# Order of weight splits, additions to x and scaled rows in a one-core decoder trunk

**Profiler page.** The page is one execution under the profiler, slowest core; times in us unless marked ns, Lnnn a source line. Parts: engine busy times, 40 slices in busy tenths (PEclk is TensorE's granted clock), DMA queues, the critical chain, the costliest instruction groups (busy, mean ns, idle before and its releaser), DMA issues.

```text
span 2394.7 us, 44104 instructions
## 1 busy us (share of the span) xinstructions
PE 2325.5 (97%) x19160; PEld 2285.4 (95%) x19160; DVE 1338.7 (56%) x1310; ACT 885.6 (37%) x729; POOL 164.5 (7%) x179
## 2 busy tenths in 40 slices
PE   7999998999999999999999988989999999999998
PEld 6999997999999999999999976979999999999998
DVE  7578556655445554455655672675554455544554
ACT  6433344433333333333453342543333333333332
POOL 0000212100000000000201023230000000000003
PEclk9999999999999999999999998999999999999999
DMA  6655764455555555555555465545555555555553
GB/s 239 199 189 175 230 204 166 158 177 180 184 178 176 181 181 181 176 179 182 184 167 193 156 203 185 186 162 176 175 178 184 182 175 177 182 184 176 176 181 119
DMA packets 376209, 433.22 MB, mean 181 GB/s; under 512 B 7936, under 2 KB 344144, under 8 KB 375582
## 3 DMA queue, kind: packets, MB, share of 16 engines
q1 hardware_dynamic: 365838, 397.50, 50.6%
q0 software_dynamic: 9552, 33.68, 4.0%
q10 hardware_dynamic: 720, 0.58, 0.1%
HBM read 426.21 MB, written 6.45 MB: 181 GB/s over the span
## 4 chain that ended last, share of the span: by engine, by line
PE 89%; DVE 5%; DMA 3%; ACT 2%; DVEq 1%; issue 0%; POOL 0%; SPq 0%; ACTq 0%
PE acc L724 28%; PE acc L726 28%; PE acc L725 28%; DVE wlo L1200 2%; ACT whi L436 1%; DVE xs L1249 1%; DMA raw<-in_pool_w_out 1%; PE acc L823 1%; DMA xs_flat<-in_cache_win_v 0%; PE acc L802 0%; DMA raw<-in_ffn_w_gate 0%; DMA raw<-in_mem_w_k 0%; DMA raw<-in_dil_w_o 0%; PE acc L803 0%; PE acc L804 0%
## 5 line engine op out<-in xcount | busy, mean ns | idle before, releaser
L1200 DVE TENSOR_TENSOR wlo<-raw,whi 128x2048 fp32r<-128x2048 f32 x372 | 856.2, 2304 | 569.1 <-ACT whi L436 548.0
L724 PE MATMUL acc<-xs,whi 128*128 128x264 f32 (+1 forms) x3776 | 1081.6, 286 | 7.2 <-DVE x L1255 4.5
L726 PE MATMUL acc<-xs,wlo 128*128 128x264 f32 (+1 forms) x3776 | 1073.6, 284 | 0.0
L725 PE MATMUL acc<-xs,whi 128*128 128x264 f32 (+1 forms) x3776 | 1072.8, 284 | 0.0
L436 ACT ACTIVATE whi<-raw 128x2048 fp32r<-128x2048 f32 x372 | 710.6, 1913 | 924.4 <-DMA raw<-in_ffn_w_up 327.8
L724 PEld LDWEIGHTS acc<-xs,whi 128*128 128x128 f32 x3776 | 709.9, 188 | 8.5 <-DVE x L1255 5.2
L726 PEld LDWEIGHTS acc<-xs,wlo 128*128 128x128 f32 x3776 | 713.8, 189 | 0.0
L725 PEld LDWEIGHTS acc<-xs,whi 128*128 128x128 f32 x3776 | 711.4, 188 | 0.2
L724 PE MATMUL acc<-hA,whi 128*128 128x264 f32 (+1 forms) x1216 | 346.9, 285 | 7.1 <-DVE x L1255 2.8
L726 PE MATMUL acc<-hA,wlo 128*128 128x264 f32 (+1 forms) x1216 | 345.7, 284 | 0.0
L725 PE MATMUL acc<-hA,whi 128*128 128x264 f32 (+1 forms) x1216 | 345.0, 284 | 0.0
(11 more groups left out here) (255 smaller groups left out, 1253.3 us busy)
## 6 DMA issues: line engine op xcount, KB each, us to landing
raw<-in_ffn_w_gate SPq DMA_DIRECT2D x88, 1024.0 KB, 5.0
raw<-in_ffn_w_up SPq DMA_DIRECT2D x88, 1024.0 KB, 5.0
raw<-in_ffn_w_down SPq DMA_DIRECT2D x88, 1024.0 KB, 5.3
raw<-in_dil_w_q SPq DMA_DIRECT2D x24, 1024.0 KB, 5.1
raw<-in_pool_w_in SPq DMA_DIRECT2D x16, 1024.0 KB, 5.3
raw<-in_pool_w_out SPq DMA_DIRECT2D x16, 1024.0 KB, 5.4
raw<-in_mem_w_v SPq DMA_DIRECT2D x8, 1024.0 KB, 7.8
raw<-in_mem_w_k SPq DMA_DIRECT2D x8, 1024.0 KB, 5.1
```

The costliest lines, as they stand in the source:

```text
L724: mm(out, w_hi, hi_, start=first, stop=False)
L725: mm(out, w_hi, lo_, start=False, stop=False)
L726: return mm(out, w_lo, hi_, start=False, stop=last)
L1200: v.tensor_tensor(wlo[:, n % NSPLIT, :], raw[:, n % NSPLIT, :], whi[:, n % NSPLIT, :].bitcast(F32), ALU.subtract).then_inc(lo_ready, 1)
```

**Timings so far.**

- time, median of 3: 2397.09 us (2396.15 to 2398.17)
- profiled execution, its own time: 2396.78 us
- span of the profile: 2394.7 us
- TensorE matmul busy: 2325.5 us (97%)
- VectorE busy: 1338.7 us (56%)
- ScalarE busy: 885.6 us (37%)
- GpSimd busy: 164.5 us (7%)
- DMA: 433.22 MB, mean 181 GB/s
- mean granted TensorE clock: 0.992
- chain that ended last: PE 89%, DVE 5%, DMA 3%, ACT 2%

**Reference program.**

```python
def _pool_mix(u_ext, n_q, w_group, scale):
    ...
    p = jnp.stack(parts, axis=2).astype(u_ext.dtype)
    z = jnp.einsum('nlgc,gcd->nlgd', p, w_group).reshape(n, n_q, D_POOL)
    return z * scale

def _mem_attend(h, mk, mv, w_q, w_o):
    n, length, _ = h.shape
    q = (h @ w_q).reshape(n, length, MEM_HEADS, MEM_HEAD_DIM)
    sc = jnp.einsum('nlhd,nmhd->nhlm', q, mk).astype(jnp.float32) * (MEM_HEAD_DIM ** -0.5)
    p = jax.nn.softmax(sc, axis=-1).astype(mv.dtype)
    o = jnp.einsum('nhlm,nmhd->nlhd', p, mv).reshape(n, length, MEM_DIM)
    return o @ w_o

for l in range(DEPTH):
    ...
    if l < N_A_LAYERS:
        x = x + _pool_mix(u_ext, t, pool_w_group[l], pool_scale[l]) @ pool_w_out[l]
    else:
        x = x + _dilated_mix(h, dil_w_q[j], dil_w_o[j], attend)
    x = x + _mem_attend(_rmsnorm(x, norm_mem_q[l]), mem_k[l], mem_v[l], mem_w_q[l], mem_w_o[l])
    x = x + _swiglu(_rmsnorm(x, norm_ffn[l]), w_gate[l], w_up[l], w_down[l])
```

**Change tried.** In the memory output projection, VectorE does additions to `x` ahead of splits that stood before them, and the split of block mo+5 moves behind all of them, to the start of the SwiGLU; ScalarE does its high tiles ahead of its splits there. In the memory attention, VectorE's splits of mo+2 and mo+3 move out of the samples' steps, the first behind them and the second into the projection. The scaled rows `zF` of the pooling get a place for each of eight items in the buffer of `xs`, in place of two in `tmp`, and the wait for `h_ready` ahead of them goes. Ahead of the dilated attention's queries, the splits of dq and dq+1 are taken apart, with four tiles between.

```diff
--- before.py
+++ after.py
@@ -187,7 +187,7 @@
         stage2 = att[:, 1024:2048]
         stage_m = tmp[:, 0:1024]
         stage_u = kv_flat[:, 0:1024]
-        zF = tmp[:, 0:4 * T].rearrange("p (j m t) -> p j m t", j=2, m=2)
+        zF = xs_flat[:, 0:16 * T].rearrange("p (j m t) -> p j m t", j=8, m=2)
         gain_rows = att[:, 2048:2304]
         VT = att[:, 2048:2048 + 4 * T].rearrange("p (h t) -> p h t", h=KVH)
 
@@ -484,10 +484,12 @@
 
             def high_items(gen, l):
 
+                upto(N0[f"mo{l}"] + 3)
                 for i in range(4):
-                    upto(N0[f"mo{l}"] + min(i + 3, 5))
                     for j in range(2):
                         high_tiles(gen, 4 * i + 2 * j, G0[f"mo{l}"] + 2 * i + j)
+                    if i:
+                        upto(N0[f"mo{l}"] + min(i + 3, 5))
 
             def memory_keys_turned(l, b):
 
@@ -529,7 +531,6 @@
                 head_exp(3)
                 upto(mo + 2)
                 samples_exp(0)
-                upto(mo + 3)
                 samples_exp(1)
 
             def ffn(l):
@@ -619,11 +620,10 @@
                 for j in range(2):
                     g = G0["grp"] + 2 * gi + j
                     eng.wait_ge(half_used, 2 * (N0["grp"] + gi) + 1 + j)
-                    eng.wait_ge(h_ready, 8 + (2 * gi - 1 + j if gi else 0))
                     eng.wait_ge(acc_free, g)
                     for m in range(2):
                         c = GAIN["scale"][0] + 4 * gi + 2 * j + m
-                        last = nc.scalar.activation(zF[:, j, m, :], acc[:, 2 * (g % 2) + m, 0:T], ACT.Copy, scale=gains[:, c:c + 1])
+                        last = nc.scalar.activation(zF[:, 2 * gi + j, m, :], acc[:, 2 * (g % 2) + m, 0:T], ACT.Copy, scale=gains[:, c:c + 1])
                     last.then_inc(acc_free, 1)
             for j in range(8):
                 upto(N0["wout"] + 2 * j + 3)
@@ -640,12 +640,14 @@
             root(STAT["kv"])
             upto(N0["vsh"] + 3)
             side_copy(SIDE["kt"], stage)
+            upto(N0["dq"])
             side_copy(SIDE["kt"] + 1, stage2[0:TS, 0:MEMD])
-            upto(N0["dq"] + 1)
             for m in range(0, DC, 2):
                 if m % 8 == 0:
                     eng.wait_ge(half_used, 2 * (N0["vsh"] + 3 + m // 8))
                 high_tiles("mix1", m)
+                if m == 2:
+                    upto(N0["dq"] + 1)
             dil = [(S[:, 0:768], S[:, 0:768], 0, 4), (S[:, 768:1152], S[:, 768:1152], 1, 5)]
             for hp in range(4):
                 for j in range(6):
@@ -1431,7 +1433,7 @@
                     block_used(N0["grp"] + gi)
                     eng.wait_ge(acc_free, G0["grp"] + 2 * gi + j + 1)
                     h, t = (hA, 4 * gi + 2 * j) if gi < 2 else (hB, 4 * gi + 2 * j - 8)
-                    split_h(h, slice(t, t + 2), zF[:, j])
+                    split_h(h, slice(t, t + 2), zF[:, 2 * gi + j])
             eng.drain()
             eng.wait_ge(stored[0], STORED[0])
             for j in range(2):
@@ -1555,14 +1557,12 @@
                 head_finish(1)
                 head_turned()
                 samples_probabilities(0)
-                upto(mo + 2)
                 samples_max(1)
                 head_finish(2)
                 head_turned()
                 samples_turned(0)
                 samples_probabilities(1)
                 head_finish(3)
-                upto(mo + 3)
                 samples_turned(1)
                 samples_rows(0)
                 following(eng, t_ready)
@@ -1570,17 +1570,20 @@
                 samples_rows(1)
                 following(eng, t_ready)
                 samples_out(ab[:, 1, TP:TP + P], NH_MEM, 1).then_inc(h_ready, 1)
-                eng.drain()
+                upto(mo + 2)
 
             def mem_layer(l):
                 mem_attention(l)
                 for i in range(4):
-                    upto(N0[f"mo{l}"] + i + 2)
                     for j in range(2):
                         block_used(N0[f"mo{l}"] + i, half=1 + j)
                         add_x(G0[f"mo{l}"] + 2 * i + j, 4 * i + 2 * j)
                         if i + j:
                             low_tiles(f"ffn{l}", 4 * i + 2 * j - 2)
+                        if i == 0 and j == 0:
+                            upto(N0[f"mo{l}"] + 3)
+                        if i == 2 and j == 0:
+                            upto(N0[f"mo{l}"] + 4)
                 low_tiles(f"ffn{l}", DC - 2)
 
             def ffn(l, gen):
```

**Forecast.** TensorE, busy for 97% of the span, was taken as the bound, so only its waits could be won: 6 + 2 + 1.6 + 1.5 + 1.7 = 12.8 us, less some new waits, gave 11 us less, 2386 us, range 2381 to 2392.5.

**Effect.** The kernel now needs 0.53% less time.

The changed kernel takes 2385.07 us, median of five runs (2384.66 to 2387.0), where the kernel before takes 2397.09 us (2396.15 to 2399.63). The ratio is 0.9947, 95% interval 0.9936 to 0.9959: 12.0 us less. The profiled execution took 2385.98 us, and its span is 2383.9 us, against 2394.7 us before. TensorE is busy for 2320.1 us (97%), and its mean granted clock is 0.994.

The account below looks back on a forecast made before the run.

Parts of the forecast that it names:

- Attention: Memory attention, both layers: with both splits behind the samples, TensorE's waits shrink by 4.4 + 1.5 = about 6 us.
- all of the shorter ones: Memory attention: TensorE's 1.5 us of waits for the copy behind the split of mo+3 would be won whole.
- Projection: Output projections: some 6 us of waits for additions to x end, 4 us return at the second SwiGLU block; 2 us stay.
- 1.6 us of clock: Layer 0, after the idle stretch: the low clock, 0.80 over 8 us, costs 1.6 us, expected back.
- The rival: Each SwiGLU's first item: mo+5's late split and squares hold TensorE 5 us or more, lowering its clock; ends about 2399 us.
- Pooling: Pooling: ScalarE's wait for VectorE and the 2.1 us wait go; the weights' DMA may keep part, so 1.5 us.
- Queries: Queries of layer 1: the 1.7 us wait for xs goes.

**Why the prediction was right, and where its steps missed.**

The forecast was 11 us less, 2386 us with a range of 2381 to 2392.5; measured was 12.0 us less, 2385.07 us. The main cause of the gain is the order of VectorE's work in the two memory layers. Splits of later weights stood in VectorE's in-order stream between steps that TensorE was waiting for. With them moved, the two memory attentions are 6.8 us shorter and the two output projections with their SwiGLUs 4.5 us. With only the attention's splits put back the kernel took 2390.04 us, 5.0 us more than the changed kernel, and with only the projection's order put back 2389.08 us, 4.0 us more; in the first case the attention stages grew by 7.4 us and the projections by none, in the second the projections by 7.3 us and the attentions by 0.3 us. Both put ScalarE's splits back as well; that VectorE's order is what counts is read from TensorE's waits, which name VectorE; no run separates the two.

That the parts add up to about the forecast is partly luck: a low clock in layer 1 that the forecast had put at nothing gave back 2.9 us, about what the samples' waits (1.8 us) and the queries (1.1 us) fell short.

- **Attention: about 6 us forecast, 6.8 us measured, but put together otherwise.** TensorE's wait for the prompt head's copy, which VectorE makes before TensorE weighs the values, fell from 6.1 to 1.9 us in two layers, 4.2 us against 4.4 forecast. The step that missed is "all of the shorter ones": the 1.5 us of waits for the samples' copy did not turn into time, since TensorE came to the sample values before their load had landed and waits 1.8 us for it instead. What made up for it was left out of the sum: in layer 1 the granted clock behind the old wait had been 0.70 over 10.23 us, and it is 1.00 now; the same 136 matmuls kept TensorE busy for 8.86 us then and for 5.99 us now, 2.9 us less (in layer 0, where the clock had been at 1.00 all along, it was 5.99 us before as well). Put together, 4.2 - 0.3 + 2.9 = 6.8 us.
- **Projection: 2 us of waits and 1.6 us of clock forecast, 4.5 us measured.** TensorE's waits for additions to `x` ahead of the SwiGLU were 3.2 and 3.0 us in the two layers and are 0.83 and 0.49 us, where the forecast had them end; the late split of block mo+5 costs 1.2 us in each layer, where the forecast had 2 us in each. Together these are 3.7 us against the forecast's 4, and 6.2 - 3.7 = 2.5 us stay. The clock, 0.78 over the 7.64 us of the first SwiGLU block in layer 0 before, stayed at 1.00: 1.7 us. The 0.3 us that are left of the 4.5 were not traced. The rival, that the late split and the squares behind it hold TensorE 5 us or more in each SwiGLU, did not come about.
- **Pooling: 1.5 us forecast, its size not clear of the noise.** TensorE's wait of 2.05 us for ScalarE's scaled rows is gone. With the old places of these rows alone put back the kernel took 2386.68 us, 1.6 us more, with overlapping ranges; in the profiles the stretch up to the first memory queries is on average 1.4 us shorter in the four kernels with the new places than in the two with the old ones, within a scatter of 3.5 us. In the profile of the changed kernel itself nothing of it was left: a weight load took 15.59 us to land, TensorE waited 2.47 us for it, and the clock fell to 0.61 for 4 us. Why this load takes between 13.7 and 15.6 us from one profile to the next stays open.
- **Queries: 1.7 us forecast, 0.6 us measured.** This step failed. The forecast took the split of block dq+1 to stand behind four low tiles on VectorE, as the diff has it; an earlier line of the same loop already works off both splits, so that only ScalarE's order changed and TensorE still waited 1.1 us. With that earlier line cut back, so that VectorE too splits block dq+1 behind four low tiles, the kernel took 2381.72 us, 3.4 us less than the changed kernel; 1.6 us of that lie in the stage of the shared K/V and the queries, and the rest is not explained by it.

On the clock: the granted clock was 0.50 from 1568 to 1572 us of the kernel before and is 1.00 in most stretches, so its two levels here are 1.2 and 2.4 GHz. The Trainium skill, "TensorE: Matmul & The Clock Gate", the section "Part 1: The HAM clock gate", has the gate at either of these two levels; the traces of this case agree, and values between, such as 0.59 or 0.70, are means over stretches that hold both.

**What to carry to other kernels.**

On an engine that works in order, prepare weights for later where the engine would idle anyway, not between two steps that the busiest engine waits for; two splits of 2.3 us in the wrong place cost 2.6 us in one layer here and 4.2 us in the other, where the clock fell behind the wait (put back into the changed kernel, 4.4 and 3.0 us). When a wait is taken away, look for what lands next (here a load, for which TensorE then waited 0.9 us in each layer) before counting all of it. And when a diff moves a "work off up to n", check whether an earlier call on the same engine has already got there, as it had for the queries.

**What the runs showed of the hardware that was not expected.**

- The clock's fall is not fixed to a wait. Ahead of the sample values TensorE waited 3.2 us in layer 0 and 2.9 us in layer 1, both in the kernel before and in the changed kernel with only the attention's two splits put back. Before, the clock stayed at 1.00 in layer 0 and fell in layer 1; with the two splits put back it fell in both, and the attention of layer 0 took 47.26 us against 45.42 us. In the changed kernel, with a wait of 1.0 us there, it stayed at 1.00 in both layers. It also fell after a wait of 2.47 us ahead of the pooling's output weights, and not after 1.4 us at the same place in the kernel with the attention's splits put back.
- A split that takes 2.28 us as a rule took 3.41 us at 412.08 us of the changed kernel, with GpSimd adding squares from 412.00 to 413.34 us; it delayed the addition that TensorE then waited 0.83 us for. At 398.47 us the split started ahead of GpSimd's square and took 2.28 us, and the square took 3.04 us, where most take 1.07 us. The Trainium skill, "SBUF — State Buffer", the section "Who interferes with whom", says of the port pair that VectorE and GpSimd share that "Issue order, not op shape, decides who blocks"; these two places agree with it.
